# Second layer's modulation inside the context attention's steps of the first pass; first norm's sums alternating with the first modulation groups

### What is the reference?

```python
for l in range(DEPTH):
    mod = (jax.nn.silu(c) @ w_mod[l] + b_mod[l])[:, None, :]
    mod_c = jax.nn.silu(c_ctx) @ w_mod[l] + b_mod[l]
    sh1, sc1, gt1, sh2, sc2, gt2 = jnp.split(mod, 6, axis=-1)
    ...
    h = rms_norm(x, g_norm1[l]) * (1.0 + sc1) + sh1
    lat, con = project_heads(h, w_in[l], rope), project_heads(hc, w_in[l], None)
    ...                                    # three kinds of attention
    x = x + gt1 * merge_branches(...)
    h2 = rms_norm(x, g_norm2[l]) * (1.0 + sc2) + sh2
    x = x + gt2 * peer_ffn(h2, peer_wq[l], peer_keys[l], peer_u[l], peer_v[l])
    if not last:
        ya_c, yb_c, yc_c = ...             # context attention, same weights
        xc = xc + gt1c * merge_branches(...)
        xc = xc + gt2c * peer_ffn(...)
return rms_norm(x, g_final)
```

### What was edited?

The 24 pairs of the second layer's modulation move in the stream: they came after the first pass's weights and were used in the second pass, spread over 90 picks, and now come between the pairs of the context's queries and those of its merge. A group's two pairs are now multiplied in a step of the context attention, copied to one of two row buffers, and turned into columns in a later step. The context attention gets 44 picks instead of 53, the merge 59 instead of 50. At the start, the norm's sums of squares alternate with the first four modulation groups, `x` is loaded ahead of the constants, each of the inputs has a semaphore of its own, the exponentials of lambda come after the projection, and the second split of a weight pair comes inside the scaling. The buffer set aside for the descriptors of GpSimd's DMAs is set to 8192 bytes.

```diff
-MOD_PARTS = [(0, 0, MOD_FIRST), (0, MOD_FIRST, MOD_GROUPS), (1, 0, MOD_GROUPS // 2), (1, MOD_GROUPS // 2, MOD_GROUPS)]
+MOD_PARTS = [(0, 0, MOD_FIRST), (0, MOD_FIRST, MOD_GROUPS)]
...
-TOKENS_AT = [spread(1, (REST_UNIT_TICKS, 28)) + spread(31, (NORM_TICKS, 10), (CTX_Q_TICKS, 25), (ATTENTION_TICKS, 53), (HEAD_TICKS, 7), (MERGE_TICKS, 50),
+TOKENS_AT = [spread(1, (REST_UNIT_TICKS, 28)) + spread(31, (NORM_TICKS, 10), (CTX_Q_TICKS, 25), (ATTENTION_TICKS, 44), (HEAD_TICKS, 7), (MERGE_TICKS, 59),
...
-             spread(1, (TOK_TICKS + UPDATE_TICKS, 10), (2 * MOD_TICKS, 90))
+             spread(1, (TOK_TICKS + UPDATE_TICKS, 10))
              + spread(124, (NORM_TICKS, 14), (proj_ticks(LAT_1), 96), (UPDATE_TICKS, 10)),
...
     QKV_AT.append(run(RUN_PAIRS[CTX_Q], "raw", again=first))
+    run(MOD_PAIRS, "mod")
     MERGE_AT.append(run(MERGE_PAIRS, "raw", again=merge))
     WOUT_AT.append(run(WOUT_PAIRS, "raw", again=merge + MERGE_PAIRS))
     WQ_AT.append(run(WQ_PAIRS, "raw", again=queries))
-    run(MOD_PAIRS, "mod")
...
@@ context attention, TensorE @@
+                def second_columns(g):
+                    pe.wait_ge(mod_row_copied, MOD_GROUPS + g + 1)
+                    for u in range(4):
+                        at = N_LAT + 2 * u
+                        last = mm(ps[:, 6, at:at + 2], mod_row[:, g % 2, tile_of(u)], sel, start=True, stop=True)
+                    last.then_inc(mod_cols_done, 1)
+
+                def second_group(g):
+                    if g:
+                        pe.wait_ge(mod_row_copied, MOD_GROUPS + g)
+                    for pair in range(2):
+                        mod_pair(MOD_GROUPS + g, pair, 7)
...
                 for k in range(ATTENTION_TICKS):
                     if k % 2 == 0:
                         if k // 2 in CTX_STEPS:
                             scores(k // 2)
+                        if 0 <= k // 2 - 1 < MOD_GROUPS:
+                            second_group(k // 2 - 1)
...
@@ values(u), TensorE @@
+                    second_columns(u)
                     for qt in range(2):
-                        y = ps[:, 6 + qt, 0:P]
+                        y = ps[:, 6, tile_of(qt)]
@@ behind_ctx, TensorE (the same two lines leave ScalarE's) @@
                 pe.wait_ge(x_ready, 32)
-                yield from mod(2, (2, 3))
-                yield from mod(3, (2, 3))
                 yield from sums(4)
@@ start, TensorE @@
-            at_once(sums(0))
-            at_once(mod(0, (6, 7)))
+            first_sums, first_kinds = sums(0), mod(0, (6, 7))
+            for _ in range(2):
+                next(first_kinds)
+                pe.wait_ge(const_in_sem, 16)
+                next(first_sums)
+                next(first_sums)
+            at_once(first_kinds)
             proj_both()
@@ context attention, ScalarE @@
+                def second_row(g):
+                    act.wait_ge(mod_group_done, MOD_GROUPS + g + 1)
+                    if g >= 2:
+                        act.wait_ge(mod_cols_done, len(MOD_PARTS) + g - 1)
+                    nc.scalar.activation(mod_row[:, g % 2, :], ps[:, 7, :], ACT.Copy).then_inc(mod_row_copied, 1)
@@ start, ScalarE @@
-            act.dma_start(const[:, :], const_in_dram).then_inc(inputs_in, 16)
-            act.dma_start(x[:, :, :], x_in).then_inc(inputs_in, 16)
+            act.dma_start(x[:, :, :], x_in).then_inc(x_in_sem, 16)
+            act.dma_start(const[:, :], const_in_dram).then_inc(const_in_sem, 16)
...
-            act.wait_ge(lam_dots, 1)
-            nc.scalar.activation(lam[:, 4:8], lam[:, 0:4], ACT.Exp).then_inc(lam_exps, 1)
-            act.wait_ge(inputs_in, 48)
-            nc.scalar.activation(identr[:, :], ident, ACT.Copy).then_inc(ident_ready, 1)
-            at_once(squares(0))
+            act.wait_ge(x_in_sem, 16)
+            first_squares, first_kinds = squares(0), mod(0, (6, 7))
+            next(first_kinds)
+            next(first_squares)
+            next(first_squares)
+            next(first_kinds)
+            next(first_squares)
+            next(first_squares)
+            next(first_kinds)
+            next(first_kinds)
             root(root_at(0), norm_views(0)[0])
...
             proj_both()
+            act.wait_ge(lam_dots, 1)
+            nc.scalar.activation(lam[:, 4:8], lam[:, 0:4], ACT.Exp).then_inc(lam_exps, 1)
@@ start, GpSimd @@
+            pool.wait_ge(mod_row_copied, MOD_FIRST)
             pool.dma_start(rope_l[0], rope_in).then_inc(rope_in_sem, 16)
@@ scale_shift, VectorE @@
                     last.then_inc(scaled, 1)
+                    if c == 1 and early is not None:
+                        split(early)
@@ copy_y, VectorE @@
-                    v.tensor_scalar(yt_c[:, u, :].rearrange("p (q t) -> p q t", q=2), ps[:, 6:8, 0:P],
-                                    0.5 if u < 8 else 1.0, None, ALU.mult).then_inc(y_copied, 1)
+                    v.tensor_copy(mod_raw[:, 4 * u:4 * u + 4, :], ps[:, 6, N_LAT:N_LAT + 8].rearrange("p (u s) -> p u s", s=2))\
+                        .then_inc(mod_cols_copied, 1)
+                    v.tensor_scalar(yt_c[:, u, :], ps[:, 6, 0:N_LAT], 0.5 if u < 8 else 1.0, None, ALU.mult)\
+                        .then_inc(y_copied, 1)
@@ start, VectorE @@
-            split(dense(QKV_AT[0]) + 1)
-            at_once(scale_shift(0, gains[0][0], [0, 1], h1_0))
+            at_once(scale_shift(0, gains[0][0], [0, 1], h1_0, early=dense(QKV_AT[0]) + 1))
...
-    nc = bacc.Bacc("TRN2", target_bir_lowering=False, num_devices=1)
+    nc = bacc.Bacc("TRN2", target_bir_lowering=False, num_devices=1, dynamic_dma_scratch_size=8192)
```

### Where does the old version spend its time?

One profiled execution on the slowest core, in us unless ns is written; L12 is line 12 of the kernel. 1 busy time (PEld: TensorE's weight loads), 2 busy tenths in 40 slices (PEclk: granted clock), 3 DMA queues, 4 the chain that ended last, 5 costly groups with the idle time before them and its releaser, 6 DMA issues.

```text
span 3105.8 us, 33307 instructions
## 1 busy us (share of the span) xinstructions
PE 2330.2 (75%) x11404; PEld 1352.9 (44%) x11404; DVE 1855.6 (60%) x4461; ACT 1233.0 (40%) x3361; POOL 849.2 (27%) x790
## 2 busy tenths in 40 slices
PE   5998998777669989665656688768998865555565
PEld 3787896443336645221212344217798621111111
DVE  3328655776855554586657554455864687666654
ACT  4215533344843243342333433244643434333333
POOL 0000001333332233343334443320000344444442
PEclk8999998988989999787767999969999988878777
DMA  6531246989989999999999999963044899999996
GB/s 255 217 133 48 96 162 244 413 347 378 394 345 389 402 421 407 383 401 421 388 421 405 414 421 421 421 288 122 22 163 150 332 383 422 421 421 421 419 422 288
DMA packets 139705, 1011.33 MB, mean 326 GB/s; under 512 B 15632, under 2 KB 15760, under 8 KB 17168
## 3 DMA queue, kind: packets, MB, share of 16 engines
q0 software_dynamic: 112032, 810.08, 63.8%
q1 hardware_dynamic: 27216, 196.45, 16.4%
q10 hardware_dynamic: 288, 2.69, 0.2%
HBM read 1008.10 MB, written 1.05 MB: 325 GB/s over the span
## 4 chain that ended last, share of the span: by engine, by line
PE 42%; DMA 30%; DVE 15%; ACT 6%; issue 3%; POOL 3%; ACTq 0%; POOLq 0%; DVEq 0%; SPq 0%
DMA att<-experts_in,att 28%; PE ps L1252 13%; DVE att L2426 5%; PE ps L612 4%; PE ps L1112 4%; PE ps L614 4%; PE ps L613 4%; POOL att L1854 3%; DMA ring<-stream_in 2%; PE ps L913 2%; DVE ring_lo L1900 2%; PE ps L1162 2%; ACT wt_hi L1356 2%; ACT att L1658 1%; PE ps L879 1%
## 5 line engine op out<-in xcount | busy, mean ns | idle before, releaser
L1252 PE MATMUL ps<-att 128*64 128x512 f32 x3072 | 977.8, 771 | 660.7 <-ACT att L1658 654.0
L1854 POOL DMA_INDIRECT att<-experts_in,att x768 | 838.9, 1092 | 1785.5 <-PE ps L1252 1202.0
L2426 DVE CUSTOM_DVE_ANT_0 att<-att 128x1024 f32<-128x1024 f32 x768 | 930.2, 1224 | 626.9 <-DMA att<-experts_in,att 615.4
L1252 PEld LDWEIGHTS ps<-att 128*64 128x64 f32 x3072 | 224.6, 163 | 1279.9 <-ACT att L1658 918.0
L1651 ACT ACTIVATE att<-att 128x1 f32<-128x1 f32 x768 | 154.4, 201 | 1050.2 <-DVE att L2426 1040.2
L1900 DVE TENSOR_TENSOR ring_lo<-ring,wt_hi 128x2048 fp32r<-128x2048 f32 x68 | 155.8, 2292 | 250.0 <-ACT wt_hi L1356 249.9
L1658 ACT ACTIVATE att<-const,att 128x64 f32<-128x64 f32 x768 | 267.1, 348 | 71.7 <-ACT att L1653 1.5
L1653 ACT ACTIVATE att<-att 128x1 f32<-128x1 f32 x768 | 226.1, 294 | 25.1
L1356 ACT ACTIVATE wt_hi<-ring 128x2048 fp32r<-128x2048 f32 x68 | 129.7, 1910 | 164.1 <-PE ps L614 86.8
L612 PE MATMUL ps<-h,wt_hi 128*128 128x256 f32 (+1 forms) x360 | 114.5, 318 | 19.7 <-DVE h L1914 11.0
L1844 POOL DMA_DIRECT2D att<-bias_in x16 | 8.9, 556 | 436.2 <-DVE stat L2093 413.1
(11 more groups left out here) (252 smaller groups left out, 3678.4 us busy)
## 6 DMA issues: line engine op xcount, KB each, us to landing
ring<-stream_in SPq DMA_DIRECT2D x183, 1024.0 KB
att<-experts_in,att POOLq DMA_INDIRECT x768
att<-bias_in POOLq DMA_DIRECT2D x16, 256.0 KB, 2.9
spare<-stream_in SPq DMA_DIRECT2D x3, 1024.0 KB, 7.0
x<-x_in ACTq DMA_DIRECT2D x1, 2048.0 KB, 8.2
out<-att SPq DMA_DIRECT2D x1, 1024.0 KB, 3.9
const<-const_in ACTq DMA_DIRECT2D x1, 576.0 KB, 4.3
att<-lambda_in SPq DMA_DIRECT2D x1, 256.0 KB, 11.4
```

Source lines behind the costliest of these rows:

```text
L1252: last = mm(ps[HALF * s:HALF * (s + 1), d, :], diag[:, (m + s) % DIAGS, :], rows[:, (m + s) % SLOTS, D + 512 * d:D + 512 * (d + 1)], start ...
L1854: nc.gpsimd.indirect_dma_start(out=rows[:, m % SLOTS, :], out_offset=None, in_=experts_in, in_offset=bass.IndirectOffsetOnAxis(ap=index[:, ...
L2426: v.tensor_tensor_reduce(out=u_row, in0=u_row, in1=dup[:, n // HK, n % 2, :], scale=1.0, scalar=0.0, op0=ALU.mult, op1=ALU.add, accum_out= ...
```

### What were the times without the change?

| | before |
|---|---|
| time, median of 3 runs | 3107.65 us (3103.76 to 3109.7) |
| profiled execution, its own time | 3107.62 us |
| its span | 3105.8 us |
| TensorE matmul busy | 2330.2 us, 75% |
| VectorE busy | 1855.6 us, 60% |
| ScalarE busy | 1233.0 us, 40% |
| expert rows fetched | 768 indirect DMAs, 810.08 MB in their queue |
| weights streamed | 183 pairs of 1024 KB through the ring |
| mean DMA rate over the span | 326 GB/s |
| DMA rate where the third pass runs alone | 421 to 422 GB/s a slice |

### What was predicted before the run?

The prediction took DMA to bound the kernel wherever picks run with little beside them, and PE the merge. From 3107.65 us, less 52 (second pass), plus 45 (first pass), less 11 (start), it forecast 3089 us, between 3070 and 3106.

### What happened to the run time?

Faster: a run takes 1.3% less time than it did.

| | before | after |
|---|---|---|
| time, median | 3108.62 us (3103.76 to 3109.7, 4 runs) | 3065.59 us (3064.45 to 3070.03, 4 runs) |
| ratio | | 0.9873, 95% interval 0.9861 to 0.9885 |
| profiled execution's span | 3105.8 us | 3063.0 us |
| TensorE matmul busy | 2330.2 us | 2321.0 us |
| VectorE busy | 1855.6 us | 1862.3 us |

The account below looks back on a forecast made before the run.

Parts of the forecast that it names:

- The second pass is bound by bytes: Second pass, around the modulation: engines move 399 to 421 GB/s, so 25.2 MB leaving it are 60 us at 421 GB/s.
- VectorE keeps 8 of the 60 us: Second pass: a 140 us stretch shrinks towards 110 with 105 us of VectorE work left, so only 52 of 60 us gained.
- Only some 15 us of DMA time were idle there to be filled: First pass, context attention and merge: little idle DMA time takes the moved bytes, so the pass grows by about 45 us.
- The attention, with the moved pairs in it, would grow from 140 to 169 us: Context attention, first pass: 44 picks and 24 pairs, 71 MB, take 169 us at 421 GB/s, against 140 before.
- The merge grows by 17 us, on TensorE: Merge, first pass: PE-bound, nine more picks add 17 us, at 3.68 us of PE per two picks at the lower clock.
- the other bound that the prediction named: Merge, first pass: the DMA's bound for 59 picks and 18 pairs, 192 us.
- The start gives 11 us, and it lasts: Kernel start: the projection starts 11 us earlier than 53.84 us, and most of this lasts, since PE bounds what follows.
- The weight pairs' 5 us: Kernel start: with the modulation groups alternating with the sums, the weight pairs arrive some 5 us sooner.
- The way to the other side: Context attention: modulation groups' waits stall PE's queue, 200 us instead of 169; second pass gives only 40; 3132 us; slower 0.07.

### Why was the prediction right in direction and too small in size?

The main cause of the 43 us: the weights of the second layer's modulation, 24 pairs of 1 MB, left the second pass, where the DMA engines were almost never idle (410 of 421 GB/s over 349 us), and went to the context attention and merge of the first, where 36.3 us of DMA time lay unused within 356 us (368 and 388 GB/s); after the change 0.9 us of that is left. With the bytes of these pairs cut to a sixteenth, and all matmuls, copies and waits kept, the old kernel took 3057.68 us beside 3109.9, 52 us less, and the changed kernel 3046.27 us beside 3065.59, 19 us less. So the same bytes cost about 50 us in the old place and 19 in the new one. The start gave 7 to 9 us more.

The prediction was 3089 us, from 52 us gained in the second pass, 45 lost in the first and 11 gained at the start; the measured terms are 59, 24 and 9. (A pick is one fetch of expert rows, 1.05 MB; idle DMA time is a stretch's length x (1 - its rate / 421 GB/s).)

- **The second pass is bound by bytes.** Right, and shown by the 52 us above. From pick 272 to pick 384 the bytes fell by 24.9 MB, which is 59 us at 421 GB/s, and the pass got 59 us shorter.
- **VectorE keeps 8 of the 60 us.** Wrong. I took 105 us of VectorE's work in a stretch that would shrink to 110 us as a limit. Over the 112 picks around it VectorE is busy 238.34 of 288.2 us, and the idle DMA time in them did not grow: 9.1 us before, 7.5 us after.
- **"Only some 15 us of DMA time were idle there to be filled."** This is the step that failed: 19 us of gain were forecast and 43 measured, and 21 of the 24 us between them lie here. In the attention and merge of the first pass the idle time was 36.3 us. The prediction set the picks of the attention's slots against a stretch of 140 us that was cut by eye; its 53 old picks are 55.6 MB, 132 us at 421 GB/s, which leaves 8 us. But between the first score matmul and the first merge matmul lay 60 picks (the seven of the head norm too) and 176.3 us, at 368 GB/s, of which 22.2 us were idle. The rows quoted with the prediction said it without any count: 140 us at 358 GB/s and 176 us at 387 GB/s lack 21 and 14 us of what 421 GB/s would need.
- **The attention, with the moved pairs in it, would grow from 140 to 169 us.** Wrong for the same reason: with the head norm it grew by 12.8 us, from 176.3 to 189.1, and not by 29. Before, it was not the DMA engines that held it. With the new slots alone (44 picks instead of 53 in the attention, 59 instead of 50 in the merge) in the old kernel, it took 173.3 us at 309 GB/s, and nine picks fewer had freed only 3 us; in the changed kernel with the modulation's bytes cut to a sixteenth it took 173.0 us.
- **The merge grows by 17 us, on TensorE.** Right in size, by luck in its first reason: it went from 179.4 to 195.8 us up to the output projection. The prediction took a pick's matmuls at 1.84 us, from a row of the attention at the lower clock; in the merge the granted clock was 0.99 and 0.98, near the higher level, and a pick's matmuls took 1.0 us (before, then after):

```profile
913.40:1092.80 179.40, 49.54 (x202) 12.21 (x200) 0.99 0.97 388
912.30:1108.10 195.80, 59.84 (x242) 14.82 (x240) 0.98 1.01 419
```

  In the merge TensorE's busy time rose by 11.6 us only, from 176.93 to 188.55, and it is now idle for 7 of the 195.8 us. What sets the new length is the other bound that the prediction named, the bytes: 82.0 MB at 421 GB/s are 195 us. That the new slots fill the merge is half of their point. With the old slots in the changed kernel the merge ran at 387 GB/s and the kernel took 3084.48 us, 19 us more; with the new slots in the old kernel it took 3117.87 us, 12 us more than before.
- **The start gives 11 us, and it lasts.** Right in kind, too high: the projection starts 7.9 us earlier. The weight pairs' 5 us were near (the modulation's rows are ready 4.5 us sooner), but the scaling behind them gave 3.4 us and not the 6 that make up the 11. The first pick comes 9.3 us earlier. With the old start put back in the changed kernel its first pick came 6.9 us later, its last 10.9, and the kernel took 3074.09 us, 8.5 us more.
- **The way to the other side, stalls of TensorE's in-order queue that make the attention 200 us long,** did not come. From the first score matmul to the first merge matmul TensorE was idle for 62.4 us before and 51.2 us after, and all of it was waiting for the diagonals that ScalarE makes for the picks, none for the modulation's copies or pairs (before, then after: us in total, times, longest):

```profile
PE ps L1252 <- ACT att L1658: 62.4, 20, 7.1
PE ps L1265 <- ACT att L1670: 51.2, 21, 7.1
```

Both the second pass and the sum rest on 421 GB/s as the DMA engines' full rate. The Trainium skill, page "DMA: Bandwidth & Descriptors", section "Where 436 GB/s comes from", names 435 GB/s for the ports and about 358 GB/s for one core's share of HBM, and says that for transfers between HBM and SBUF the HBM side binds. By that rule the old attention, at 368 GB/s, would have been full and the pairs would have cost their whole time there, some 70 us as an estimate from the page's 358. This trace does not agree: reads from HBM hold 421 GB/s for 189 us on end, and the 368 left room: with the modulation's bytes added the same stretch ran at 421. The page's section "Measured (HBM→SBUF, 128 partitions, SWDGE, issued from GpSimd)" has 425 GB/s for 16 MB on a single core with its neighbour at rest, and that figure is the one near these 421.

### What carries over to other kernels?

Before moving bytes, add up the idle DMA time of both places as duration x (1 - rate / best rate), between marks that exist in both traces, and charge the new place only with what exceeds it. A stretch that is full on a compute engine (the old merge, TensorE busy 176.93 of 179.4 us) and one that is held by neither the DMA engines nor one full engine (the old attention) can both hide free DMA time; after the move, spread the remaining transfers so that neither is left with any, since here the slots alone were a loss of 12 us and the same slots with the moved bytes a gain of 19. Price a move by terms that are checked against a whole stretch's length, and not against a window cut by eye.

### What was not expected?

- From its first score matmul to the first merge matmul the context attention takes 173 to 176 us with 50, 51 or 60 picks in it, with or without the modulation's matmuls, as long as the pairs' bytes are out of it. That its own chain of steps sets this is the likely reading; no run changed the steps.
- Setting the descriptor buffer of GpSimd's DMAs to 8192 bytes shows no cost, though no run changed it alone: the third pass, from pick 512 to pick 767, took 644.3 us before and 641.3 after, at up to 422 GB/s in both.
- Leaving fifteen sixteenths of the bytes out in the old place shortened the second pass by 11 us less than moving the whole modulation did. Some 4 us are the bytes still loaded. The other 7 show as idle DMA time; the likely cause is the 28 us of matmuls that stay in the queue in which the picks' matmuls stand, but that was not tested alone.
